# A decoder layer on 8 cores: order of the output projection, of ScalarE's work beside it, and the tile parts of the down projection

### What is the reference?

```python
D_MODEL = 2048; D_FF = 5632
u = _layernorm(x) * (1.0 + sc1) + sh1
p = u @ w_in                                   # gated conv columns, q, k, v, o, gates
yc, conv_new = _causal_dwconv(cg * hc, conv_buf, w_conv)
y_conv = bg * yc                               # 1024 channels
...                                            # mLSTM in chunks -> y_mlstm, 1024 channels
mix = jnp.concatenate([y_conv, y_mlstm], axis=-1) @ w_out
x = _layernorm(ALPHA * x + (1.0 + g1) * mix) * ln1_g + ln1_b
u2 = _layernorm(x) * (1.0 + sc2) + sh2
up = u2 @ w_up
a, g = jnp.split(up, 2, axis=-1)
ac, ffn_new = _causal_dwconv(a, ffn_buf, w_ffn_conv)
y = (jax.nn.silu(ac) * g) @ w_down
x = _layernorm(ALPHA * x + (1.0 + g2) * y) * ln2_g + ln2_b
```

### Which lines change?

The early groups leave out block 7 beside 14 and 15, and wait for the convolution's block 6 instead of 7. TensorE has its own order of groups (PESEQ, with banks by PEBANK), in which the three last groups of quarter 2 come forward, ahead of tile index 6's other ones; the load into their place is issued after tile index 5's last add. ScalarE's order through the norms is written out. The up projection begins with block 0 of its four groups and asks for fewer finished tiles ahead of them. The columns of tile index 7 are both written by VectorE. The parts of the down projection are 5 and 4 tiles in quarter 0 (before 7 and 2), and in quarter 3 the first part has 3 tiles (before 2).

```diff
-OUTSEQ += [(7, 2), (7, 0), (8, 2), (7, 1), (7, 3), (8, 0), (8, 1), (8, 3)]
+OUTSEQ = OUTSEQ[:24] + [(6, 2), (6, 0), (6, 1), (6, 3), (7, 2), (7, 0), (7, 1), (7, 3), (8, 2), (8, 0), (8, 1), (8, 3)]
+PESEQ = OUTSEQ[:24] + [(6, 2), (7, 2), (8, 2)] + [_g for _g in OUTSEQ[24:] if _g[1] != 2]
+PEBANK = {_g: _n % 6 if _n < 27 else [3, 4, 5, 0][(_n - 27) % 4] for _n, _g in enumerate(PESEQ)}
...
-for _i, _t in enumerate([(7, 8, 9, 10, 13), (8, 10, 11, 13, 16), (12, 14, 15, 16, 18), (16, 17, 18, 19, 22), (20, 21, 22, 23, 26),
-                         (24, 25, 26, 27, 30), (28, 29, 30, 31, 33), (33, 34, 34, 35, TAIL), (TAIL, TAIL, TAIL, TAIL, TAIL)]):
+for _i, _t in enumerate([(7, 8, 9, 13), (8, 10, 11, 16), (12, 14, 15, 18), (16, 17, 18, 22), (20, 21, 22, 26),
+                         (24, 25, 26, 32), (28, 29, 30, 35), (32, 33, 34, TAIL), (TAIL, TAIL, TAIL, TAIL)]):
...
+EARLY_K, LATE_K = [0, 1, 2, 3, 4, 5, 6, 8, 9, 10, 11, 12, 13], [7, 14, 15]
...
-DPARTS = [(TILES[:7], TILES[7:]), (TILES[:5], TILES[5:]), (TILES[:5], TILES[5:]), (TILES[:2],) + tuple([_t] for _t in TILES[2:])]
+DPARTS = [(TILES[:5], TILES[5:]), (TILES[:5], TILES[5:]), (TILES[:5], TILES[5:]), (TILES[:3],) + tuple([_t] for _t in TILES[3:])]
...
                     for b in range(3):
-                        drained(("cv", 7, 0, b))
+                        drained(("cv", 6, 0, b))
...
-                out_group(TILES[i], nb, range(14))
+                out_group(TILES[i], nb, EARLY_K)
...
+        for b in range(3):
+            drained(("cv", 7, 0, b))
         for c in range(10):
             drained(("hT", 3, c))
-        for n, (i, nb) in enumerate(OUTSEQ):
-            out_group(TILES[i], nb, range(14, KC) if n < len(EARLY_AT) else range(KC))
+        for n, (i, nb) in enumerate(PESEQ):
+            out_group(TILES[i], nb, LATE_K if n < len(EARLY_AT) else range(KC))
...
             if u[1] == 0:
-                for i in range(7):
+                for i in range(4):
                     ln2_done(i)
-                for b in (0, 1):
-                    up_group("ua", 0, b, b)
-                for b in (0, 1):
-                    up_group("ug", 0, b, 2 + b)
+                up_group("ua", 0, 0, 1)
+                up_group("ug", 0, 0, 4)
+                up_group("ua", 1, 0, 2)
+                up_group("ug", 1, 0, 5)
+                for i in range(4, 7):
+                    ln2_done(i)
+                up_group("ug", 0, 1, 0)
                 ln2_transposes(7)
-                for b in (0, 1):
-                    up_group("ua", 1, b, 4 + b)
-                for b in (0, 1):
-                    up_group("ug", 1, b, b)
+                up_group("ug", 1, 1, 3)
+                up_group("ua", 0, 1, 1)
+                up_group("ua", 1, 1, 2)
                 ln2_transposes(8)
                 ln2_done(7)
                 ln2_done(8)
                 for j in (0, 1):
-                    up_group("ua", j, 2, 4 + 2 * j)
-                    up_group("ug", j, 2, 5 + 2 * j)
-                up_count[0] = 4
+                    up_group("ua", j, 2, 1 + j)
+                    up_group("ug", j, 2, 6 + j)
+                up_count[0] = 8
...
-        for i in (7, 8):
-            bank = done(("xT", "ln2", i, 1))
+        for i, half in ((7, 0), (7, 1), (8, 1)):
+            bank = done(("xT", "ln2", i, half))
...
-        for k in range(TAIL):
-            for i in LN2T_AT.get(k - 1, []):
-                if i > 0:
-                    columns("ln2", i, col_of(TILES[i]), 2, 3, (0, 1))
-            for i in MEAN_AT.get(k, []):
-                out_deviation(i)
-            for i in NORM2_AT.get(k, []):
-                second_norm(i)
+        out_deviation(0)
+        out_deviation(1)
+        second_norm(0)
+        out_deviation(2)
+        second_norm(1)
+        columns("ln2", 1, col_of(TILES[1]), 2, 3, (0, 1))
+        out_deviation(3)
+        second_norm(2)
+        columns("ln2", 2, col_of(TILES[2]), 2, 3, (0, 1))
+        second_norm(3)
+        out_deviation(4)
+        columns("ln2", 3, col_of(TILES[3]), 2, 3, (0, 1))
+        second_norm(4)
+        out_deviation(5)
+        columns("ln2", 4, col_of(TILES[4]), 2, 3, (0, 1))
+        second_norm(5)
+        out_deviation(6)
+        second_norm(6)
+        out_deviation(7)
+        columns("ln2", 5, col_of(TILES[5]), 2, 3, (0, 1))
+        columns("ln2", 6, col_of(TILES[6]), 2, 3, (0, 1))
         out_deviation(8)
+        second_norm(7)
...
+        e.wait_ge(x1_out[0].h, x1_out[0].at(6))
+        up_rows(0, 0)
+        e.wait_ge(x1_out[1].h, x1_out[1].at(7))
+        e.wait_ge(ac.h, ac.at(("xn1", 7)))
+        up_rows(1, 0)
         second_norm(8)
...
-        for b in (0, 1):
-            up_rows(0, b)
-        columns("ln2", 7, col_of(TILES[7]), 2, 3, (0,))
-        for b in (0, 1):
-            up_rows(1, b)
+        up_rows(0, 1)
+        up_rows(1, 1)
         columns("ln2", 8, col_of(TILES[8]), 2, 3, (0,))
...
             out_add(k)
-            if i == 8 and nb != 1:
-                load(ESEQ[{2: 0, 0: 1, 3: 2}[nb]])
+            if (i, nb) in ((5, 3), (8, 0), (8, 3)):
+                load(ESEQ[{5: 0, 8: 1 + nb // 3}[i]])
```

More of the change, by code:

```diff
@@ L215 @@
 OUTSEQ = [(0, 0), (0, 3), (1, 0), (0, 1), (1, 3), (1, 1), (0, 2), (1, 2)] + [(_i, _nb) for _i in range(2, 7) for _nb in range(4)]
-OUTSEQ += [(7, 2), (7, 0), (8, 2), (7, 1), (7, 3), (8, 0), (8, 1), (8, 3)]
+OUTSEQ = OUTSEQ[:24] + [(6, 2), (6, 0), (6, 1), (6, 3), (7, 2), (7, 0), (7, 1), (7, 3), (8, 2), (8, 0), (8, 1), (8, 3)]
+PESEQ = OUTSEQ[:24] + [(6, 2), (7, 2), (8, 2)] + [_g for _g in OUTSEQ[24:] if _g[1] != 2]
+PEBANK = {_g: _n % 6 if _n < 27 else [3, 4, 5, 0][(_n - 27) % 4] for _n, _g in enumerate(PESEQ)}
 TAIL = len(OUTSEQ)
 MISC2_AT = 13
-MEAN_AT, PASS1_AT, PASS2_AT, NORM2_AT, LN2T_AT = {}, {}, {}, {}, {}
-for _i, _t in enumerate([(7, 8, 9, 10, 13), (8, 10, 11, 13, 16), (12, 14, 15, 16, 18), (16, 17, 18, 19, 22), (20, 21, 22, 23, 26),
-                         (24, 25, 26, 27, 30), (28, 29, 30, 31, 33), (33, 34, 34, 35, TAIL), (TAIL, TAIL, TAIL, TAIL, TAIL)]):
-    for _d, _s in zip((MEAN_AT, PASS1_AT, PASS2_AT, NORM2_AT, LN2T_AT), _t):
+MEAN_AT, PASS1_AT, PASS2_AT, LN2T_AT = {}, {}, {}, {}
+for _i, _t in enumerate([(7, 8, 9, 13), (8, 10, 11, 16), (12, 14, 15, 18), (16, 17, 18, 22), (20, 21, 22, 26),
+                         (24, 25, 26, 32), (28, 29, 30, 35), (32, 33, 34, TAIL), (TAIL, TAIL, TAIL, TAIL)]):
+    for _d, _s in zip((MEAN_AT, PASS1_AT, PASS2_AT, LN2T_AT), _t):
         _d.setdefault(_s, []).append(_i)
 EARLY_AT = {len(FILL) + _n: _n for _n in range(3)}
+EARLY_K, LATE_K = [0, 1, 2, 3, 4, 5, 6, 8, 9, 10, 11, 12, 13], [7, 14, 15]
 DK = [[(0, 16), (16, 10), (26, 9), (35, 9)]] + [[(11 * _g, 11) for _g in range(4)]] * 3
-DPARTS = [(TILES[:7], TILES[7:]), (TILES[:5], TILES[5:]), (TILES[:5], TILES[5:]), (TILES[:2],) + tuple([_t] for _t in TILES[2:])]
+DPARTS = [(TILES[:5], TILES[5:]), (TILES[:5], TILES[5:]), (TILES[:5], TILES[5:]), (TILES[:3],) + tuple([_t] for _t in TILES[3:])]
 def rows_of(t):
@@ L694, in shift_gates @@
                     m.then_inc(PS.done[4], 1)
-        out_count = [0]
         def out_group(t, nb, ks):
-            bank = PS.marks[("o", t, nb)][0] if ks[0] > 0 else out_count[0] % 6
+            bank = PEBANK[(TILES.index(t), nb)]
             u = ("out", nb)
@@ L702, in out_group @@
             if ks[0] == 0:
-                out_count[0] += 1
                 if t == 8:
@@ L1604, in vector_program @@
         out_pass2(8)
-        for i in (7, 8):
-            bank = done(("xT", "ln2", i, 1))
+        for i, half in ((7, 0), (7, 1), (8, 1)):
+            bank = done(("xT", "ln2", i, half))
             c0 = col_of(TILES[i])
             for kk in range(8):
-                x = e.tensor_scalar(out=uT[:, 8 + kk, c0:c0 + 128], in0=PSb[bank][:, kk, 0:128], scalar1=modT[:, 3, 8 + kk, 0:1], scalar2=modT[:, 2, 8 + kk, 0:1], op0=ALU.mult, op1=ALU.add)
+                k = 8 * half + kk
+                x = e.tensor_scalar(out=uT[:, k, c0:c0 + 128], in0=PSb[bank][:, kk, 0:128], scalar1=modT[:, 3, k, 0:1], scalar2=modT[:, 2, k, 0:1], op0=ALU.mult, op1=ALU.add)
                 if kk == 7:
@@ L2007, in silu @@
             e.activation(out=cbuf[:, :], in_=cbuf[:, :], func=AF.Silu).then_inc(*step(("silu", j)))
-        second_norm(8)
-        e.wait_ge(x1_out[0].h, x1_out[0].at(6))
-        e.wait_ge(x1_out[1].h, x1_out[1].at(7))
-        for b in (0, 1):
-            up_rows(0, b)
-        columns("ln2", 7, col_of(TILES[7]), 2, 3, (0,))
-        for b in (0, 1):
-            up_rows(1, b)
+        e.wait_ge(x1_out[0].h, x1_out[0].at(6))
[3 more added lines that the diff above has]
+        up_rows(1, 0)
+        second_norm(8)
+        up_rows(0, 1)
+        up_rows(1, 1)
         columns("ln2", 8, col_of(TILES[8]), 2, 3, (0,))
```

### Where does the old version spend its time?

The page is one execution under the profiler, slowest core; times in us unless marked ns, Lnnn a source line. Parts: engine busy times, 40 slices in busy tenths (PEclk is TensorE's granted clock), DMA queues, the critical chain, the costliest instruction groups (busy, mean ns, idle before and its releaser), DMA issues.

```text
span 2175.8 us, 34203 instructions; the slowest of 8 cores (2144.0 to 2175.8 us)
## 1 busy us (share of the span) xinstructions
PE 1934.6 (89%) x11790; PEld 1066.5 (49%) x11790; DVE 869.3 (40%) x1805; ACT 526.6 (24%) x1183; POOL 254.8 (12%) x381
## 2 busy tenths in 40 slices
PE   1345989999999999989778999999999999899987
PEld 1213444445555555544345666666666664344433
DVE  3402541002555555557654333343433430311257
ACT  2201421223444444522752111111211110000000
POOL 1100011010101010103231011101011010100000
PEclk9566989999999999999899999999999999999999
DMA  9996799685958696893396567789345555669675
GB/s 193 185 147 128 164 121 134 103 112 70 152 103 149 104 176 116 142 198 116 136 162 93 69 84 100 98 108 117 40 58 65 72 78 94 117 135 165 118 183 204
DMA packets 311352, 267.28 MB, mean 123 GB/s; under 512 B 59720, under 2 KB 296072, under 8 KB 305160
## 3 DMA queue, kind: packets, MB, share of 16 engines
q0 software_dynamic: 256720, 157.33, 56.9%
q1 hardware_dynamic: 54464, 107.76, 16.2%
HBM read 379.07 MB, written 43.31 MB: 194 GB/s over the span
## 4 chain that ended last, share of the span: by engine, by line
PE 72%; DMA 11%; DVE 8%; issue 4%; ACT 3%; another core or an unknown queue 1%; DVEq 1%; POOL 0%; SPq 0%; ACTq 0%; POOLq 0%
PE ps L973 29%; PE ps L1035 15%; PE ps L669 9%; PE ps L725 9%; PE ps L708 3%; DMA XT<-xp 2%; DMA R<-w_ada 2%; DMA D<-w_down 2%; DMA C0f<-C 1%; DMA R2b<-w_ada 1%; DMA R<-w_up 1%; DVE stt L1064 1%; PE ps L583 1%; PE ps L748 1%
## 5 line engine op out<-in xcount | busy, mean ns | idle before, releaser
L1035 PE MATMUL ps<-D,zT 128*128 128x512 bf16 (+1 forms) x1584 | 349.5, 382 | 15.5 <-DMA D<-w_down 13.9
L725 PE MATMUL ps<-uT,R 128*128 128x364 bf16 x1920 | 317.7, 318 | 0.0
L973 PE MATMUL ps<-uT,WB 128*128 128x364 bf16 x1728 | 267.9, 316 | 0.0
L973 PE MATMUL ps<-uT,WC 128*128 128x364 bf16 x1728 | 267.9, 316 | 0.0
L1035 PEld LDWEIGHTS ps<-D,zT 128*128 128x128 bf16 (+1 forms) x1584 | 155.7, 100 | 209.1 <-issue 33.2
L725 PEld LDWEIGHTS ps<-uT,R 128*128 128x128 bf16 x1920 | 179.0, 97 | 107.3 <-issue 9.9
L973 PEld LDWEIGHTS ps<-uT,WB 128*128 128x128 bf16 x1728 | 166.7, 97 | 100.6 <-issue 1.7
L973 PEld LDWEIGHTS ps<-uT,WC 128*128 128x128 bf16 x1728 | 167.1, 97 | 98.9
L669 PE MATMUL ps<-R,uT 128*128 128x512 bf16 (+1 forms) x576 | 132.8, 387 | 0.0
L669 PE MATMUL ps<-R,uTp 128*128 128x512 bf16 x512 | 121.3, 393 | 9.4 <-DMA R<-w_in 9.4
L1624 DVE TENSOR_SCALAR abuf<-abuf,small 128x4 f32<-128x4 f32 x44 | 10.1, 228 | 292.8 <-ACT abuf L2003 292.8
(11 more groups left out here) (338 smaller groups left out, 2251.4 us busy)
## 6 DMA issues: line engine op xcount, KB each, us to landing
WB<-w_up POOLq DMA_DIRECT2D x18, 1024.0 KB, 13.5
WC<-w_up POOLq DMA_DIRECT2D x18, 1024.0 KB, 13.9
R<-w_ada POOLq DMA_DIRECT2D x16, 1024.0 KB, 28.9
XT<-xp SPq DMA_DIRECT2D x16, 1024.0 KB, 11.9
R<-w_in POOLq DMA_DIRECT2D x16, 1024.0 KB, 22.2
C0f<-C SPq DMA_DIRECT2D x64, 256.0 KB, 6.2
o_sC<-C0f SPq DMA_DIRECT2D x64, 256.0 KB, 6.8
R2a<-w_ada POOLq DMA_DIRECT2D x12, 1024.0 KB, 9.7
```

What stands on the lines that cost most here:

```text
L725: m = e.matmul(PSt[bank][:, 0:bn], lhsT=WT[SLOT[u]][:, k, c0:c0 + 128], rhs=uT[:, k, b0:b0 + bn], start=(k == 0), stop=(k == KC - 1))
L973: m = e.matmul(PSt[bank][:, 0:bn], lhsT=WT[SLOT[u]][:, k, c0:c0 + 128], rhs=uT[:, k, b0:b0 + bn], start=(k == 0), stop=(k == KC - 1))
L1035: m = e.matmul(PSt[bank][0:rows, :], lhsT=zT[:, k0 + k, col_of(t):col_of(t) + rows], rhs=WT[SLOT[u]][:, k, :], start=(g == 0 and k == 0), ...
```

### How fast was the old version?

| what | value |
|---|---|
| time, median of three | 2182.63 us |
| the profiled execution's own time | 2177.44 us |
| its span on the slowest core (core 7) | 2175.8 us |
| spans of the eight cores | 2144.0 to 2175.8 us |
| TensorE busy | 1934.6 us (89%) |
| VectorE / ScalarE / GpSimd busy | 869.3 (40%) / 526.6 (24%) / 254.8 us (12%) |
| mean granted TensorE clock of the core | 0.950 |
| output projection's stretch on core 7 | about 959 to 1113 us |
| up projection's stretch | about 1122 to 1799 us |
| down projection's stretch | 1800 to 2164 us |
| load of the up projection's first weights, in the chain of waits | from 1098.00, 22.73 us |
| last addend of the convolution's output (VectorE yT L1279) | from 957.40, 0.54 us |
| w_out's last quarter (R0): issued at, issue to landing of the loads into R | 951.6, 15.1 to 22.7 us |
| loads of w_down's second to fourth piece: first issue, DMA engines busy until | 1799.2, about 1834 us |
| VectorE busy between 2090 and 2176 us | 63.99 of 86 us, nine tiles |

### What happened to the run time?

Faster: a run takes 1.3% less time than it did.

The changed kernel is faster: the ratio of its time to that of the kernel before is 0.9867 (95% interval 0.9818 to 0.9916), 29 us of 2182.4. Between the two profiled executions alone the slowest core's span fell by 17.6 us.

The account below looks back on a forecast made before the run. TensorE, busy for 89% of the span, was taken as the bound; 6 + 5.6 + 9 + 4 + 6 = 30.6 us, of which 25 were taken because cores differ, gave 2157.5 us, between 2148 and 2170.

Parts of the forecast that it names:

- Early groups without the convolution's last block: Before the early groups TensorE idles 8.3 us; without that block some 3 us stay and all that follows moves up about 6 us.
- w_out's last quarter lands before it is needed: At the early groups: w_out's last quarter, issued at 951.6, lands in time although the groups start earlier.
- The columns of one tile ahead of the next norm: In the 11.7 us wait near 1044: tile index 1's columns, written before index 2's norm, leave the path, saving 5.6 us.
- The first up weights asked for earlier: Ahead of the up projection: weights asked for some 30 us earlier on TensorE's clock, so the 9.0 us wait vanishes.
- The up projection's start: Slow first and last 64 matmuls and waits of 1.1 and 3.0 us: of these 8.5 us, 4 are counted as gained.
- The down projection: In the down projection the 7.9 us wait goes, as w_down's first piece is free sooner; counted as 6 us.
- the forecast's 2 us for the second piece: In the down projection: w_down's second piece, wanted 7 us sooner, may cost 2 us.
- That nothing comes of the three tiles first: In quarter 3 the 3.8 us wait shrinks, but VectorE gets its first tile 5 us later, so nothing is gained.
- VectorE's work of 64 us: At the end of quarter 3: VectorE's nine tiles keep it busy for 64 us at least.
- The way to slower: VectorE and GpSimd fall behind in four banks; up projection waits some 20 us, w_down 12 us late: 2188 us, slower 0.02.

### Why was the prediction right?

The prediction was 2157.5 us, 25 below the kernel before; measured were 29 (interval 18 to 40). The main cause of the gain is idle time of TensorE taken away in four places. On core 7, from whose rows the prediction was built, the waits ahead of the early groups of the output projection fell from 8.3 to 3.5 us, those for ScalarE's columns of the first tiles from 13.5 to 7.0, the one for the up projection's first weights from 9.0 to 0.6, and those for w_down in the down projection from 13.9 us to none. The longer end behind TensorE took 8.3 us of it back.

That the total came so close is in part luck. On core 7 the stretch from the last filler group to the end fell from 1224.7 to 1193.3 us, 31.4, and the forecast's sum was 30.6; but by stage that is 4.4 us in place of 6, 13.5 in place of 14.6, 3.9 in place of 4, and 9.6 in place of 6, so two terms too large met one too small. The slowest core after, core 4, needed 1207.9 us for the same stretch, 14.6 more than core 7, mostly by the failed step told next. The forecast's terms, one by one:

- **Early groups without the convolution's last block, 6 us.** The stretch up to the gate rows fell by 6.1 us in the median, but 0.6 to 0.9 us of that was only moved: the three matmuls that were left out are done behind the gate rows, and the next stretch took at least 43.5 us, in place of 42.6 before and 42.9 with this part undone. The step "w_out's last quarter lands before it is needed" failed. In the changed kernel three of eight cores waited 3.0 to 8.2 us for it, the slowest among them. Over four kernels with this early start and nothing held back, 18 of 32 cores waited 3 us or more; of the 16 cores with the convolution's last block awaited as before (the kernel before, and the changed one with that part undone) none did. The forecast took the landing time (21.1 us for the second half on core 7; the 22.7 us of the table of the kernel before belong to the up projection's first weights) from a trace in which the quarter had the DMA engines more to itself. The earlier start also brings the loads of rows and of the norm's weights 6 us forward, into the quarter's own transfer, whose second half then took 16.5 to 36.8 us to land in place of 17.3 to 21.3. Holding the norm's weights, the third row tile and the small outputs back until the quarter had landed brought it to 19.9 to 26.3 us and took the wait from all eight cores. With the early part undone, the median core lost only 3.6 us of the 6. The Trainium skill ("DMA: Bandwidth & Descriptors", section "Issuing engines are not separate DMA queues") says that transfers issued by different engines run on the same 16 DMA engines and interleave; here that is the software queue's w_out beside SyncE's rows, with the DMA share at 0.98 until the landing on the slowest core.
- **The columns of one tile ahead of the next norm, 5.6 us.** With them alone put back, the stage grew by 4.7 us. The norm stayed on the path, as forecast, with 7.0 us.
- **The first up weights asked for earlier, 9 us on core 7.** The wait went, as forecast (5 to 9 us before, 0.6 after); counted from the first transposes, the load is issued 24 us earlier, where some 30 were forecast. Together with the columns this came to 13.5 us on core 7 against 14.6; waits of 0.8 and 2.2 us for ScalarE's columns at the last transposes, which the forecast did not name, stand against it. With the load alone put back behind the last tile's add of its quarter, the stage took 112.3 us in place of 95.3, 17 us, and the kernel was 23 us slower, its ratio to the kernel before 0.9971. Of the parts taken back one at a time this cost most, but it is more than the early load earned against the kernel before: behind the new order of adds that late load is issued 3 us later than before and takes 25.1 us to land, not 18.9.
- **The up projection's start, 4 of 8.5 us** (its first matmuls ran longer than at the full clock, and two short waits of 1.1 and 3.0 us stood among them). The stretch of the up projection fell by 3.9 us, and tile index 8 still ends last, with 2.9 us.
- **The down projection, 6 us.** The tiles are worked in parts of 5 and 4 in place of 7 and 2, so that w_down's pieces come free earlier, and in the last quarter three tiles go first in place of two. All waits for w_down of 1 us or more went, also in quarter 3, and the forecast's 2 us for the second piece did not come: TensorE's stretch fell by 14.0 us in the median and by 17.9 on core 7. The time behind TensorE's end rose by 8.4 us, from 12.2 to 20.6, so 5.6 us were left in the median and 9.6 on core 7. With only the parts changed in the kernel before, 12 us came of it (interval 7 to 17). That nothing comes of the three tiles first was right: with two tiles there, the down stretch and the tail were 353.0 + 12.3 us, with three 345.5 + 20.6. The forecast put the limit in VectorE's work of 64 us; the traces add that the two row buffers' store and reload cost 3.5 to 12.4 us of waits on top, 1.3 to 4.5 us before.

The way to slower, by which the up projection's start waits some 20 us for columns that are finished late and w_down comes 12 us late, did not come about: the norms and columns of tile indices 5 and 6 did end later against TensorE, but that cost 3 us at the up projection's start, and w_down's pieces were in time.

### What carries over to other kernels?

A load that lands in time in the trace of the kernel before does so for that order of work only: when a stage moves forward, list the transfers that move with it, and hold back what is wanted later until the one that is wanted first has landed. Where a buffer frees the place of the next stage's weights, its readers can go first if the groups are independent: here that took away a wait of 5 to 9 us and brought new waits of 3 us for the tiles put back. Idle time of the busiest engine in the last stage is worth only what the engines behind it can follow: read whether they still wait for it at their last tiles, or only at their first.

### What did the runs show of the hardware?

- After 5.7 us without a matmul, the 32 next ones took 9.94 us in place of 7.07, at a mean granted clock of 0.71 over 10 us, so that this wait for a DMA cost 2.9 us beyond its own length. The Trainium skill ("TensorE: Matmul & The Clock Gate", section "What's actually happening") has a clock gate with two levels, 1.2 and 2.4 GHz, by how busy the engine has been; a mean of 0.71 agrees with a stretch at the lower level and one at the higher. Behind the 19 waits of 2.2 to 10.2 us for w_out in the traces, the same 32 matmuls took 8.4 to 10.0 us, with no order by the length of the wait; behind waits of 0.3 and 0.4 us they took 7.07.
- With the first three loads of up weights issued within 11 us TensorE waited 9.5 to 22.8 us for the first of them, against 4.7 to 9.0 us in the kernel before, where they were spread over 20 to 22 us. By the medians 3.1 us of that are a later issue, and 6.2 us a longer landing (25.1 against 18.9 us).
- With its row loads 17.0 to 17.9 us behind it, the second 1 MB half of w_out's last quarter landed 17.3 to 21.3 us after its issue on all 16 cores looked at. With the same 4.5 MB of rows and norm's weights 11.6 to 12.8 us behind it, it took 16.5 to 36.8 us on the changed kernel's eight.
- With the parts of 5 and 4 tiles, the 1584 matmuls of the down projection took 345.5 us on 7 of 8 cores, without a wait of a microsecond for w_down, where all eight had waited 3.5 to 7.9 us for a piece before. In the other kernels with these parts 6 of 36 cores still waited 1.4 to 3.2 us once or twice.
